# Narrow gate columns loaded apart, and the order of the spectra, taps and gate tiles

## What was changed

The gate tiles of the stream have 512 columns instead of 544. The 32 narrow columns of all eight row blocks come by a load of their own into `w_low`, which lies over `kcT` (written later, from the context's k). Each gate tile is counted in `tiles_done` by its own matmuls, and the narrow sums count in `hid_ready` instead. The first taps come behind gate tiles 0 and 1 instead of ahead of them, the second taps behind gate tile 3 instead of 1.

```diff
--- before.py
+++ after.py
@@ -252,7 +252,8 @@
         odd = cut(R1 + 2048, 2, HY)
         gnorm = cut(at, V_W); at += 512
         aT = cut(at, L, parts=HID + 2 * RANK + 1); at += 512
-        kcT = cut(at, 2, L); at += 512
+        kcT = cut(at, 2, L)
+        w_low = cut(at, KD, 2 * RANK); at += 512
         state = cut(at, 2, 4, DV); at += 1024
         dec = cut(at, 2, 2, 2, CHUNKS); at += 32
         modf = cut(at, 2, KD, 2); at += 32
@@ -411,7 +412,7 @@
 
         for m in range(2):
             part(f"ada{m}", k_tiles(w_ada, m * D, (m + 1) * D))
-        part("ga", k_tiles(w_in, COL_G, COL_HY))
+        part("ga", k_tiles(w_in, COL_G, COL_A))
         part("qkv", k_tiles(w_in, 0, COL_G))
         part("hy0", k_tiles(w_in, COL_HY, COL_HY + D))
         part("hy1", k_tiles(w_in, COL_HY + D, D_IN))
@@ -543,6 +544,7 @@
                     sp.dma_start(dft, d["c_dft"].rearrange("p (t f) -> p t f", t=TT)).then_inc(filter_loaded, 16)
                 if t == upto_tile["ga"]:
                     sp.dma_start(cn, d["ctx"][0].rearrange("(t p) d -> p t d", p=P)).then_inc(ctx_loaded, 16)
+                    sp.dma_start(w_low, w_in[:, COL_A:COL_HY].rearrange("(k p) n -> p k n", p=P)).then_inc(gla_loaded, 16)
                     sp.dma_start(brow, d["b_ada"]).then_inc(gla_loaded, 16)
                     sp.dma_start(tri, d["c_tri"].rearrange("p (a b t) -> p a b t", a=2, b=3)).then_inc(gla_loaded, 16)
                     sp.dma_start(mask, d["c_mask"]).then_inc(gla_loaded, 16)
@@ -686,7 +688,7 @@
             link(pool.tensor_scalar(a_mix[:, :, :], modf[:, 1], 1.0, None, ALU.add))
             link(pool.tensor_tensor(a_mix[:, :, :], a_mix[:, :, :], gm, ALU.mult))
             pool.tensor_copy(b_mix[:, :, :], modf[:, 0]).then_inc(mix_ready, 1)
-            pool.wait_ge(gla_loaded, 96)
+            pool.wait_ge(gla_loaded, 112)
             pool.wait_ge(g_taken, 1)
             pool.tensor_tensor(sgate, sgate, gnorm.unsqueeze(1).broadcast_to([P, TT, V_W]), ALU.mult).then_inc(sgate_ready, 1)
             pool.wait_ge(spec_ready, 2)
@@ -1282,7 +1284,7 @@
             for i in range(PARTS_1):
                 low_in(i)
             spectrum(1)
-            dve.wait_ge(tiles_done, upto_tile["ga"])
+            dve.wait_ge(hid_ready, 3)
             for at in (0, HID):
                 ins = dve.tensor_copy(aT[at:at + 2 * RANK, :], ps[7][at:at + 2 * RANK, 0:L])
             ins.then_inc(a_taken, 1)
@@ -1368,7 +1370,7 @@
 
 
             dve.wait_ge(zeros_set, 2)
-            dve.wait_ge(gla_loaded, 96)
+            dve.wait_ge(gla_loaded, 112)
             for hh, b in enumerate((4, 0)):
                 dve.wait_ge(scores_ready, hh + 1)
                 for par in range(2):
@@ -1837,7 +1839,7 @@
 
             def gate(m):
                 pe.wait_ge(row_taken, m + 1)
-                pe.wait_ge(gla_loaded, 96)
+                pe.wait_ge(gla_loaded, 112)
                 for n in range(2):
                     cs = slice(512 * n, 512 * n + 512)
                     pe.matmul(ps[GATE_BANK + n], pick_row[:, 0:1].broadcast_to([P, P]), modrow[:, cs], start=True, stop=False)
@@ -1884,10 +1886,6 @@
             ada(1, 0, 4)
             ada(1, 4, 8)
             mod(1, 1)
-            pe.wait_ge(xt_taken, 1)
-            pe.wait_ge(sin_done, 2)
-            pe.wait_ge(filter_loaded, 48)
-            taps(0)
 
             def products(out, lhsT, rhs, start, stop):
                 pe.matmul(out, lhsT[0], rhs[0], start=start, stop=False, skip_group_check=True)
@@ -1904,16 +1902,20 @@
                 return w_parts[i % PARTS_1]
 
 
-            ws = []
             for k in range(KD):
-                ws.append(tile())
+                w = tile()
                 pe.wait_ge(hT_ready, k + 1)
                 for t in range(TT):
-                    pe.matmul(ps[5 + t], hT[:, k, P * t:P * t + P], ws[k][:, 0:V_W], start=(k == 0), stop=(k == KD - 1))
+                    ins = pe.matmul(ps[5 + t], hT[:, k, P * t:P * t + P], w[:, 0:V_W], start=(k == 0), stop=(k == KD - 1))
+                ins.then_inc(tiles_done, 1)
                 if k == 1:
+                    pe.wait_ge(xt_taken, 1)
+                    pe.wait_ge(sin_done, 2)
+                    pe.wait_ge(filter_loaded, 48)
+                    taps(0)
+                if k == 3:
                     pe.wait_ge(filt_ready, 1)
                     taps(1)
-                if k == 3:
                     pe.wait_ge(xn_ready, 2)
                     turn_context(0)
                 if k == 4:
@@ -1923,11 +1925,12 @@
                 if k == 6:
                     spectrum(1)
             pe.wait_ge(hcT_ready, KD + 1)
-            for k, w in enumerate(ws):
+            pe.wait_ge(gla_loaded, 112)
+            for k in range(KD):
                 for s, h in enumerate((hT, hcT)):
-                    ins = pe.matmul(ps[7][HID * s:HID * s + 2 * RANK, 0:L], w[:, V_W:V_W + 2 * RANK], h[:, k, :],
+                    ins = pe.matmul(ps[7][HID * s:HID * s + 2 * RANK, 0:L], w_low[:, k, :], h[:, k, :],
                                     start=(k == 0), stop=(k == KD - 1), skip_group_check=True)
-                ins.then_inc(tiles_done, 1)
+            ins.then_inc(hid_ready, 1)
 
             pe.wait_ge(spec_ready, 2)
             pe.wait_ge(hT_ready, KD + 2)
```

## The program it belongs to

```python
p = _modulate(_rmsnorm(h, norm_mix_g[l]), mod[0], mod[1]) @ w_in[l]
q, k, v, g, a_f, a_b, hy = jnp.split(p, PROJ_SPLITS, axis=-1)      # g: 512 columns; a_f, a_b: 16 each
la_f = jax.nn.log_sigmoid((a_f @ gla_wa_f[l] + gla_ba_f[l]).astype(jnp.float32)) / GLA_GATE_NORM
...
hdn = jnp.sin(freq * (z @ w1 + b1))
hdn = jnp.sin(freq * (hdn @ w2 + b2))
h = (hdn @ w3).astype(jnp.float32).reshape(L, HY_ORDER, 2, HY_WIDTH)   # "taps"
...
jnp.fft.rfft(kern, axis=0)                                             # "spectrum", as products with a DFT matrix
```

## Baseline

| | |
|---|---|
| time, median of 3 runs | 1552.93 us (1545.44 to 1560.43) |
| profiled execution: its time, its span | 1557.21 us, 1555.1 us |
| PE busy | 1311.0 us (84%) |
| DVE busy | 635.9 us (41%) |
| ACT busy | 499.6 us (32%) |
| HBM read | 373.55 MB |
| chain that ended last | PE 65%, DMA 24%, DVE 5%, ACT 2% |
| granted TensorE clock, whole span | 0.915 |

### Its profile

One profiled execution on the slowest core, in us unless ns is written; L12 is line 12 of the kernel. 1 busy time (PEld: TensorE's weight loads), 2 busy tenths in 40 slices (PEclk: granted clock), 3 DMA queues, 4 the chain that ended last, 5 costly groups with the idle time before them and its releaser, 6 DMA issues.

```text
span 1555.1 us, 22551 instructions
## 1 busy us (share of the span) xinstructions
PE 1311.0 (84%) x9326; PEld 973.4 (63%) x9326; DVE 635.9 (41%) x931; ACT 499.6 (32%) x756; POOL 102.1 (7%) x115
## 2 busy tenths in 40 slices
PE   5989899885655655655599999999999999999997
PEld 2378665641201111111196999999999987999997
DVE  2534645520100100100187565566545447565554
ACT  2334522310000000000247543445343437444443
POOL 0010011100000000000018000000000007000000
PEclk8899999888787877777899999999999999999999
DMA  9433617979999999999961466555566741355662
GB/s 367 149 122 88 208 71 272 415 292 418 420 419 419 420 419 419 420 419 419 363 194 56 118 202 187 170 177 181 172 195 186 215 150 56 96 176 163 184 206 69
DMA packets 136924, 376.68 MB, mean 242 GB/s; under 512 B 8382, under 2 KB 55919, under 8 KB 136662
## 3 DMA queue, kind: packets, MB, share of 16 engines
q1 hardware_dynamic: 136854, 375.68, 67.1%
HBM read 373.55 MB, written 1.05 MB: 241 GB/s over the span
## 4 chain that ended last, share of the span: by engine, by line
PE 65%; DMA 24%; DVE 5%; ACT 2%; SPq 1%; POOL 1%; issue 1%; DVEq 0%; ACTq 0%
PE psum L1893 16%; PE psum L1895 16%; PE psum L1894 16%; DMA ring<-in_w_up 6%; DMA ring<-in_w_down 5%; DMA tokens<-in_w_down 4%; DMA work<-in_w_gate 4%; PE psum L2197 3%; DMA work<-in_w_down 1%; DMA ring<-in_w_gate 1%; DMA early<-in_w_gate 1%; PE psum L2069 1%; PE psum L2294 1%; PE psum L1826 1%; POOL work L739 1%
## 5 line engine op out<-in xcount | busy, mean ns | idle before, releaser
L1893 PE MATMUL psum<-parts 128*128 128x256 f32 (+1 forms) x1672 | 496.9, 297 | 11.1 <-DVE parts L1538 9.2
L1894 PE MATMUL psum<-parts 128*128 128x256 f32 (+1 forms) x1672 | 494.4, 296 | 0.0
L1895 PE MATMUL psum<-parts 128*128 128x256 f32 (+1 forms) x1672 | 494.2, 296 | 0.0
L1532 DVE TENSOR_TENSOR parts<-ring,parts 128x1024 fp32r<-128x1024 f32 x232 | 280.7, 1225 | 172.6 <-ACT parts L1012 172.0
L1893 PEld LDWEIGHTS psum<-parts 128*128 128x128 f32 x1672 | 321.8, 192 | 21.3 <-issue 13.8
L1894 PEld LDWEIGHTS psum<-parts 128*128 128x128 f32 x1672 | 321.8, 192 | 7.4 <-issue 0.2
L1895 PEld LDWEIGHTS psum<-parts 128*128 128x128 f32 x1672 | 321.8, 192 | 7.3
L1012 ACT CAST parts<-ring 128x1024 fp32r<-128x1024 f32 x232 | 239.8, 1045 | 251.5 <-PE psum L1895 216.8
L2197 PE MATMUL psum<-ring,work 128*32 128x512 f32 x512 | 89.1, 834 | 66.3 <-DMA ring<-in_w_up 33.8
L1002 ACT ACTIVATE work<-psum 128x1024 f32<-128x1024 f32 x4 | 4.1, 1024 | 381.9 <-PE psum L2197 381.9
L2197 PE MATMUL psum<-work 128*32 128x512 f32 x512 | 81.9, 781 | 44.9 <-DMA work<-in_w_gate 26.4
(11 more groups left out here) (353 smaller groups left out, 1438.9 us busy)
## 6 DMA issues: line engine op xcount, KB each, us to landing
ring<-in_w_qkv_b SPq DMA_DIRECT2D x72, 512.0 KB, 4.3
work<-in_w_gate SPq DMA_DIRECT2D x16, 2048.0 KB, 22.9
ring<-in_w_up SPq DMA_DIRECT2D x16, 2048.0 KB, 23.1
ring<-in_w_ada SPq DMA_DIRECT2D x48, 512.0 KB, 7.5
work<-in_w_down SPq DMA_DIRECT2D x12, 2048.0 KB, 23.0
ring<-in_w_gate SPq DMA_DIRECT2D x44, 512.0 KB, 4.3
ring<-in_w_up SPq DMA_DIRECT2D x44, 512.0 KB, 5.3
ring<-in_w_down SPq DMA_DIRECT2D x44, 512.0 KB, 4.3
```

The costliest lines, as they stand in the source:

```text
L1532: dve.tensor_tensor(part_of(lo_slots, t, n), ring[:, slot_2(t), 0:n], part_of(hi_slots, t, n), ALU.subtract).then_inc(lo_ready, 1)
L1893: pe.matmul(out, lhsT[0], rhs[0], start=start, stop=False, skip_group_check=True)
L1894: pe.matmul(out, lhsT[0], rhs[1], start=False, stop=False, skip_group_check=True)
L1895: return pe.matmul(out, lhsT[1], rhs[0], start=False, stop=stop, skip_group_check=True)
```

## Measured

Change in run time: -0.45%.

| | before | changed |
|---|---|---|
| median of 20 runs | 1552.24 us (1545.44 to 1560.43) | 1544.90 us (1540.77 to 1550.99) |
| ratio, 95% interval | | 0.9955 (0.9942 to 0.9969): 7.0 us, 4.8 to 9.0 |
| profiled execution, span | 1555.1 us | 1538.6 us |

The ratio is the measure. The two profiled executions differ by 16.5 us, because the one of the changed kernel was its fastest run of the twenty, 4.1 us under the median, and the one of the kernel before lay 5.0 us over its own. So times of day in the two traces are not compared, only the lengths of stretches around the change.

The account below looks back on a forecast made before the run. The prediction took the first 90 of 1,555 us as a chain in which TensorE, ScalarE and VectorE hand work over one at a time. Removing 7.3 us and losing 3.2 gave 4.1 us less: 1549 us, range 1542 to 1556.

Parts of the forecast that it names:

- The first weight splits wait for five of the eight narrow sums: Before the products: first q, k, v weight tiles are split only once five narrow sums are done; no separate size.
- The wait ahead of the products goes, 4.8 us: Between narrow sums and q, k, v products: splits run during the second spectrum, removing 4.8 us of TensorE waiting.
- The products start at the full clock, 2.5 us: At the first q, k, v products: about 23 had run at half clock; full clock saves some 2.5 us.
- TensorE waits 1.8 us for hT when the taps no longer fill that time: At the front: with the first taps moved, TensorE waits from 37.6 to 39.4 us, 1.8 us, for modulated hT.
- The ScalarE cast behind the second taps holds up the context copies: At the front: the 1.91 us cast starts only after the second taps and delays context copies; no separate loss given.
- The first spectrum comes 3.2 us later, since the taps end 8 us later: At the front: taps end about 8 us later, moving the first spectrum from 62.40 to 65.6, 3.2 us lost.
- the full clock would come over ten microseconds later: After the wait at 37.6 us: a late full clock and VectorE's filter chain sliding further would give 1556 us.

Follow-up runs that it names:

- the narrow part alone: The changed kernel with both taps back where they stood before, keeping the narrow columns' own load and the gate tiles' own count: 1547.27 us against 1551.57, ratio 0.9963.

## Review

### Why the prediction was right in the sum and wrong in a step

The forecast was 4.1 us less, 1549 us. Measured were 7.0 us less (4.8 to 9.0), 1544.9 us, within the range and in the direction forecast, by a sum in which one term had the wrong sign. That it lies in the range says little: 1542 to 1556 us also holds no change at all. And that the forecast came within 3 us is in part luck: with the term as the traces show it, the sum would have been 9.5 us.

The main cause of the outcome is that the first two weight splits no longer wait for the narrow sums. They run during the second spectrum, so the spectrum's last part on VectorE is done before TensorE needs it. With that one wait put back into the changed kernel and all else left (the splits were held one narrow sum, 0.4 us, longer than in the kernel before), the time was 1552.46 us against 1552.19 of the kernel before. With the narrow part alone, the taps left in place, the gain was 5.7 us (3.4 to 7.9).

- **The first weight splits wait for five of the eight narrow sums.** They waited for four: the chain before has 16 of the 32 pieces ahead of the split. The forecast took the wait itself from the trace, so no term hangs on it.
- **The wait ahead of the products goes, 4.8 us.** Right: the stretch from first spectrum to first product was 23.67 us with the wait and 18.82 us without it in every kernel that freed the splits, 4.85 us less.
- **The products start at the full clock, 2.5 us.** Right: from the first product to the gate products behind them 41.88 us before and 39.50 us changed, 2.38 us less; the granted clock of 80 to 90 us rose from 0.72 to 1.00. Some 21 matmuls had run at half clock, not the 23 of the forecast.
- **TensorE waits 1.8 us for hT when the taps no longer fill that time.** Right within 0.3 us: 2.03 us. It is not all new: with the taps in front and the small products as short as in the changed kernel (1.95 us), TensorE waited 1.11 us for the load of the DFT table.
- **The ScalarE cast behind the second taps holds up the context copies.** Right, and small: TensorE's wait ahead of the second half of the context is 1.08 us where it was 0.37.
- **The first spectrum comes 3.2 us later, since the taps end 8 us later.** Wrong in sign: from the same small products it came 2.2 us sooner, 24.84 us against 27.03, and the first taps ended 3.3 us later than before instead of 8 (12.8 us behind the start of the small products against 9.5). The forecast read 7.12 us for the first taps as their price and moved that price behind the gate tiles. It was their price at half clock. Behind the gate tiles they took 3.63 us, and the two tiles took 5.22 us instead of the 6.34 of before: 3.5 and 1.1 us, which is 4.6 of the 5.4 us by which the term was off. Another 0.5 us are the small products, 1.95 us against 2.41, which stand ahead of the change and differ between executions.

The forecast named as its risk that the full clock would come over ten microseconds later. It came earlier: by 42 us, where before it had come at about 50. What had kept the clock down was the taps themselves. They contract over 64 of the 128 partitions. When the first taps of the kernel before were made over 128, they took 5.37 us and the gate tiles behind them 3.60 instead of 6.34; when the changed kernel's first two gate tiles were made over 64, these took 7.16 us and the taps behind them 7.03. The Trainium skill, page "TensorE: Matmul & The Clock Gate", section "What's actually happening", says that the default state is throttled and that activity releases it. The traces agree as far as the two levels go, 0.50 and 1.00 of the granted clock. Here, though, 14 us of matmuls over 64 rows without a gap went by at 1.2 GHz, and the clock rose inside the 128-row tiles behind them, which took 5.59 us where they take some 7.1 at half clock (an estimate from the 64-row tiles, 7.16 us) and 3.63 at full.

The gain that the traces show adds up to more than the time gives: 2.2 + 4.85 + 2.4 = 9.4 us in the profiled pair, against 7.0 (4.8 to 9.0). Taking the front from the kernel with the narrow part alone (26.55 us), the sum is 8.9. Part of the front's gain hangs on when the clock falls and rises, and that differed: taps in front of the gate tiles took 7.12 us in one execution and 6.12 in another. The other 2 us or so stay open; no run isolates a place where they would be given back. In all seven kernel executions that were profiled besides the one of before, the three stretches together had shortened by more than the time, by 0.3 to 3.2 us, so part of it may be that this one execution was slow in front; that is not shown. The stretch from the gate products to the first expert product, which no edit touches, was 202.2 us before and 200.9 and 203.4 us in the two executions of the changed kernel, so it can't be read from single traces.

### What to carry to other kernels

A tile counted as used by its last reader holds back everything that waits on the count; a few columns that are read late are worth a small load and a home of their own, if the wait that they cause ends on the critical path, and the test is to put that one wait back. A duration in a profile holds for the clock at which it was taken: before a row is moved to another place in the sum, look at the granted clock of its stretch and of the place it goes to. Where TensorE starts again at half clock and matmuls over 64 partitions would come first, it is worth trying those over all 128 first, even at the price of a short wait: here that shortened the front by 2.0 to 2.2 us in the traces. What the move alone is worth in time stays open, as it gave 0.9 us and the interval (1.6 us more to 3.6 us less) holds zero.

### What the runs showed of the hardware

Matmuls of 512 columns over 64 partitions, one after another, left TensorE at 1.2 GHz where they found it there: 7.12 us of taps before, and 7.16 + 7.03 us in the kernel with two gate tiles over 64 rows. In the five executions in which 128-row matmuls came first after the pause (the changed kernel twice, the taps moved alone, the 128-row taps, the splits held back), the first group of eight pieces took 5.21 to 5.37 us and each group behind it 3.60 to 3.70, the 64-row taps too: at full clock they held it.

This does not hold for every matmul over 64 partitions. Later in the kernel before, 106 matmuls over 64 partitions, whose operands and outputs lie now in one half of the partitions and now in the other, ran with nothing else on TensorE. Each took 0.27 us or more and all of them 6.75 us, so on average some four ran at once (an estimate from these two figures). The clock rose among them, as it did in the same stretch of both executions of the changed kernel (the first line is from the timeline; the others are us, busy, granted clock, DMA share and GB/s):

```profile
190.63 6.75 PE L2031 MATMUL psum<-work 64*64 64x128 f32 x106
...
192.00:193.00 1.00, 1.00 (x24) 0.50 1.07 406
193.00:194.00 1.00, 1.00 (x24) 0.73 1.02 397
194.00:196.00 2.00, 2.00 (x36) 1.00 1.02 399
```

So what is shown of 64 rows is shown of the matmuls of the front, each alone on the array; which property of the two kinds makes the difference stays open.

The load of the narrow columns is made of runs of 128 bytes; the packets under 512 B went from 8382 to 9422 for 0.13 MB. The Trainium skill, page "DMA: Bandwidth & Descriptors", section "Why small descriptors are slow (HBM only)", says that each packet has a fixed overhead. No cost of it shows here: the narrow sums started at 74.27 us, right behind the last gate tile.
